# Hybrid encoder: the two banks of attention values change their readers, and transposes change their order

## The chip, the cores and the metric

The kernel runs on one core of one Trainium2 chip, as one program. The metric is device time in microseconds, the median of several executions; the kernel before takes 2034.8 us (three runs, 2034.26 to 2035.8).

## The reference

Two layers over x of 1024 positions by 1024 columns, both in float32. Layer A is dilated attention (16 heads of 64; three groups with window and dilation (128, 1), (512, 4), (2048, 16), merged by softmax denominators, a SiLU gate). Layer B is a bidirectional state-space mixer. Only layer A matters here:

```python
scores = jnp.einsum('bdhnqe,bdhnke->bdhnqk', qs, kb) / math.sqrt(dh)
scores = jnp.where(valid, scores + alibi, -jnp.inf)
m = jnp.max(scores, axis=-1, keepdims=True)
p = jnp.exp(scores - m)
z = jnp.sum(p, axis=-1, keepdims=True)
o = jnp.einsum('bdhnqk,bdhnke->bdhnqe', p, vb) / z      # per dilation group
lse = (m + jnp.log(z))[..., 0]
wts = jax.nn.softmax(jnp.stack(lses, axis=-1), axis=-1)  # merge of the three groups
o = jnp.einsum('bshg,bshgd->bshd', wts, jnp.stack(outs, axis=3))
y = o.reshape(bsz, s, A_WIDTH) * jax.nn.silu(gate)
```

The kernel keeps numerators apart from the weights: values are products of the unnormalised p, and the weights of the merge (`shares`) hold the division.

## The kernel before

Each engine has a program of its own, written out in order, and they meet at counting semaphores. The attention phase works on eight pairs of heads (j = 0 to 7). For a pair there are ten tiles of 128 projection columns; two tiles make a unit, computed by seven products instead of eight (a Strassen-like scheme whose forms of the weights ScalarE rounds, L1059 `round_form`, and GpSimd completes by a low part, L584). Each product is 12 matmuls of 512 columns into one bank (L699). VectorE adds the products up (`first_sums`, `second_sums`, L1467 to L1498), and ScalarE takes the results to SBUF.

Between the halves of the units lie the ten stretches of a pair, one for each duo d of score units (0 to 9). TensorE's `stretch(j, d)` issues the values of duo d - 1 (L852), the scores of duo d + 1 (L766), for d = 0, 3 and 8 eight transposes of new values (`new_v`, L785), and two groups of transposes of probabilities (`new_probs`, L776), of four or three blocks each. At d = 9 the statistics follow (L798), which SyncE sends through DRAM to be merged.

Transposes go into two banks of PSUM, `tp[0]` and `tp[1]`, in turn: an event waits until the event two before it has been taken out by VectorE (`t_free`). A duo's values are two products of half the keys each, which land in two banks that must be added: `op` (the second bank of `po`) and the bank of `tp` whose turn it is; so the values are an event ("x") in the row of transposes. ScalarE copies the first (`numerators`, L1144: from `op` to `num`), and VectorE adds the second to it there (`join_values`, L1446; for the last two duos it copies it beside it, L1452). Since "x" holds one of the two banks, the event behind the next one waits for VectorE's addition.

VectorE's `duo(d)` holds: the join of duo d - 1, at odd d a sum of the third product (`sum_of_third`, L1480), copies of transposed values, copies of transposed probabilities (L1424), the maxima of the scores of duo d + 1 (`tops`, L1403), then the sums of the projection. In the sums of duos 5, 6 and 7 it also weighs rows of the next conditioning matrix (`weigh_next`, L1558 and L1561). At the first duo of the next pair `shares` (L1535 to L1539), five dependent operations on 32 partitions, stand between the copies of values and those of probabilities. ScalarE's step of a duo copies numerators, evacuates tiles, rounds forms and takes exponentials (`softmax`, L1120). GpSimd works through the forms of the weights unit by unit (L603, L605, L613, L616, L620, and L584). The last pair has its own order (`T_LAST`, `last_pair`).

Of the kernel before, what the change touches and what calls it, by code (L numbers as in the profile page):

```python
# [118 lines left out]
def attention_phase(nc, io, keep):  # L119
# [7 lines left out]
    with ExitStack() as ctx:  # L127
# [173 lines left out]
        first_half_in, first_moved = sem("first_half_in"), sem("first_moved")  # L301
# [9 lines left out]
        def t_events(early=False):  # L311
            out = []
            for d in range(DUOS):
                if d:
                    out += [("x", d - 1)]
                v_events = [("v", V_AT[d], 0), ("v", V_AT[d], 1)] if d in V_AT else []
                p_events = [("p", 2 * d), ("p", 2 * d + 1)]
                out += p_events + v_events if d == 8 and early else v_events + p_events
                if d == 8 and early:
                    out += [("e", 0), ("e", 1)]  # L320
                if d == 9:

                    x = ("x", DUOS - 1)
                    out += [("s", 0), x, ("s", 1)] if early else [("s", 0), ("s", 1), x]
            return out
# [5 lines left out]
        T0 = 0  # L331

# [12 lines left out]
        def programs(block, after):  # L345
# [4 lines left out]
            def _(sp):  # L350
# [129 lines left out]
                def until_next_rows(j):  # L480

                    n = 5 * j + 4
                    load_x_tile(n)
                    load_y_tile(n)
                    store_y(j)
                    sp.wait_ge(t_full, T0 + NT * j + T_AT[("x", 3)] + 1)
                    load_next(j, range(3))
# [94 lines left out]
            def _(pool):  # L582
# [40 lines left out]
                def weigh(j, g):  # L623
                    dst = sums if g == 0 else wide
                    pool.wait_ge(wide_in[min(g, 1)], (32 * j + 32, 64 * j + 32, 64 * j + 64)[g])
                    pool.wait_ge(t_free, T0 + NT * j + T_AT[("x", (3, 7, 9)[g])] + 3)
                    if g == 0:
                        pool.wait_ge(first_moved, j + 1)
                    elif g == 2:
                        pool.wait_ge(first_half_in, DUOS * j + DUOS)  # L630
# [61 lines left out]
            def _(pe):  # L692
# [11 lines left out]
                def first_half(n, after_second=None):  # L704
# [6 lines left out]
                    product(n, 0, b0)  # L711
                    pe.wait_ge(w_ready, FORMS * n + 2)
# [12 lines left out]
                    product(n, 2, b2)  # L725
                    fourth_product(n)
# [7 lines left out]
                def second_half(n, between=None):  # L734
# [3 lines left out]
                    product(n, 4, b0)  # L738
                    pe.wait_ge(w_ready, FORMS * n + 6)
# [90 lines left out]
                def values(j, d, at, par):  # L830
# [24 lines left out]
                    last.then_inc(t_full, 1)  # L855
# [78 lines left out]
                def duo_values(j, d, table):  # L934
                    n = table[("x", d)]
                    values(j, d, NT * j + n, n % 2)

                def stretch(j, d, table):
# [9 lines left out]
                    new_v(j, d, table)  # L948
# [6 lines left out]
                def pair(j):  # L955

                    for d in range(DUOS):
                        n = 5 * j + (FIRST_UNITS + d // 2)
                        stretch(j, d, T_AT)
                        if d == DUOS - 1:  # L960
                            new_stats(j, T_AT)
                            second_half(n)
                        elif d % 2:
                            second_half(n)
                        else:
                            first_half(n)

                def last_pair(j):
# [5 lines left out]
                    stretch(j, 0, T_LAST)  # L974
                    first_half(a)
# [3 lines left out]
                    first_half(b, after_second=at(3))  # L979
# [27 lines left out]
                for m in range(1, 4):  # L1007
# [3 lines left out]
                    elif m == 2:  # L1011
                        pe.wait_ge(t_free, T0 + NT * (PAIRS - 1) + (T_LAST[("x", DUOS - 1)] + 3))
# [3 lines left out]
                    if m == 2:  # L1016
                        out_products(m, most[:-1])
                        pe.wait_ge(n_used, KT * PAIRS)
# [22 lines left out]
            def _(act):  # L1041
# [83 lines left out]
                def numerators(j, d):  # L1125

                    g, n0, nt = duo_of(d)
                    act.wait_ge(t_full, T0 + NT * j + (T_LAST if j == PAIRS - 1 else T_AT)[("x", d)] + 1)
# [4 lines left out]
                    if d == 0:  # L1133
                        dst, src = first_place, op[:, 0:2 * P]
                    elif g == 0:
                        dst = num[:, 0, :].rearrange("p (r n i) -> p r n i", r=16, n=8)[:, :, n0:n0 + 2]
                        src = op[:, 0:2 * P].rearrange("p (n r i) -> p r n i", n=2, r=16)
                    elif g == 1:
                        dst = num[:, 1, :].rearrange("p (a r b i) -> p a r b i", a=4, r=4, b=2)[:, :, d - 4]
                        src = op[:, 0:2 * P].rearrange("p (b a i) -> p a b i", b=2, a=4)  # L1140
                    else:
                        dst = num[:, 2, HALF * (d - 8):HALF * (d - 7)].rearrange("p (t s c) -> p s t c", t=4, s=2)[:, 0]
                        src = op[:, 0:4 * HD].rearrange("p (t c) -> p t c", t=4)
                    put(dst, src).then_inc(first_half_in, 1)  # L1144

                def first_values(j):

                    act.wait_ge(t_free, T0 + NT * j + T_AT[("x", 0)] + 3)
# [150 lines left out]
                a, b, c = LAST_UNITS  # L1299
                round_form(a, 5)  # L1300
                numerators(j, 0)
# [34 lines left out]
                round_form(c, 4)  # L1336
                round_form(c, 5)
                numerators(j, 6)
# [54 lines left out]
            def _(dve):  # L1393
# [36 lines left out]
                def join_values(j, d, table):  # L1430

                    g, n0, nt = duo_of(d)
                    n = table[("x", d)]
                    src = tp[:, n % 2, 0:2 * P]
                    dve.wait_ge(t_full, T0 + NT * j + n + 1)
                    if g < 2:
                        dve.wait_ge(first_half_in, DUOS * j + d + 1)
# [9 lines left out]
                    else:  # L1447
                        dve.wait_ge(num_used, 3 * j + 3)
                        if d == 9:
                            dve.wait_ge(n_used, KT * j + IN_NUM)  # L1450
# [2262 lines left out]
```

## Time and profile before

| | |
|---|---|
| median of three runs | 2034.8 us |
| profiled execution | 2039.31 us, span 2037.4 us |
| mean granted clock of TensorE | 0.993 |
| TensorE busy | 1951.9 us, 96% |
| VectorE busy | 1336.6 us, 66% |
| GpSimd busy | 1271.5 us, 62% |
| ScalarE busy | 1057.7 us, 52% |
| attention phase | up to about 1200 us, a full pair some 133 us |

Engines are PE (TensorE matmul), PEld (its weight loads), DVE (VectorE), ACT (ScalarE), POOL (GpSimd), SP (SyncE). A busy time counts an instruction from its start to its end; matmuls overlap, so that of PE says little of how well it is used, and where it waits is read from the idle time ahead of an instruction and from what released it. In a row of the timeline, "[2.16 <-DVE num L1446]" is the engine's idle time ahead of it and the releaser.

### The profile page before, as it was taken

The page shows a single profiled execution, that of the slowest core. Times are in us where ns is not written, and L with a number is a line of the kernel's source. Part 1 is how long each engine was busy: PE and PEld are TensorE (multiplying, and loading weights), DVE is VectorE, ACT ScalarE, POOL GpSimd, SP SyncE. Part 2 cuts the span into 40 slices and gives each one's busy share as a digit, 9 for nine tenths or more (in the row PEclk, how much of TensorE's full clock was granted, in tenths as well). Part 3 has the DMA queues.
Part 4 walks back from the last instruction along what each step waited for, and adds up shares of the span by engine and source line. Part 5 has one row for each costly group of instructions (what it writes and reads, how often), then busy time and mean ns, then how long its engine had stood idle before and what let it go on. Part 6 is the DMA issues. An engine that isn't in the chain of part 4 may idle for free.

```text
span 2037.4 us, 34018 instructions
## 1 busy us (share of the span) xinstructions
PE 1951.9 (96%) x12487; PEld 1543.8 (76%) x12487; DVE 1336.6 (66%) x2659; ACT 1057.7 (52%) x2586; POOL 1271.5 (62%) x841
## 2 busy tenths in 40 slices
PE   7999999999999999999999999899999999999998
PEld 4777777777777777777777877688778778777887
DVE  7547556476565564655657776698598498487553
ACT  5454554555545445455455255575575575575320
POOL 0566775857758668677576355376476476586572
PEclk8999999999999999999999999999999999999999
DMA  9111221222212222122125433565365355376431
GB/s 303 43 58 58 76 93 55 80 68 76 83 55 77 91 55 78 58 76 84 55 85 198 152 119 55 144 186 145 127 183 151 122 179 150 124 195 229 176 124 42
DMA packets 117605, 229.50 MB, mean 113 GB/s; under 512 B 22465, under 2 KB 55873, under 8 KB 117441
## 3 DMA queue, kind: packets, MB, share of 16 engines
q1 hardware_dynamic: 117440, 227.32, 36.3%
q8 instruction: 101, 1.65, 0.3%
q14 instruction: 64, 0.52, 0.1%
HBM read 199.42 MB, written 27.86 MB: 112 GB/s over the span
## 4 chain that ended last, share of the span: by engine, by line
PE 70%; DVE 13%; issue 5%; ACT 3%; DMA 3%; POOL 3%; SPq 3%; DVEq 0%; ACTq 0%; POOLq 0%
PE pp L699 25%; PE pp_s L2592 15%; PE po L699 8%; PE tp L776 3%; PE po L852 2%; PE sp_ L766 2%; DVE stage_s L3272 2%; PE pp_s L2796 2%; PE yo_p L2796 2%; DVE spare L1561 2%; PE st_p L2609 2%; PE st_p L2796 1%; PE fill L2796 1%; DVE vv L3193 1%; PE yo_p L2624 1%
## 5 line engine op out<-in xcount | busy, mean ns | idle before, releaser
L699 PE MATMUL pp<-h_forms_hi,w_f 128*128 128x512 f32 x1576 | 517.5, 397 | 1.5 <-POOL w_f L584 1.5
L699 PEld LDWEIGHTS pp<-h_forms_hi,w_f 128*128 128x128 f32 x1576 | 298.0, 189 | 64.9 <-POOL w_f L584 4.2
L699 PE MATMUL pp<-h_forms_lo,w_f 128*128 128x512 f32 x788 | 308.5, 391 | 0.0
L584 POOL TENSOR_TENSOR w_f<-w_raw,w_f 128x512 fp32r<-128x512 f32 x154 | 199.2, 1312 | 157.4 <-ACT w_f L1059 157.2
L2592 PE MATMUL pp_s<-h_hi,w_hi_s 128*128 128x512 f32 x624 | 269.6, 432 | 5.3 <-DVE stage_s L3272 2.7
L1120 ACT ACTIVATE prob<-prob,mz 128x256 f32<-128x256 f32 (+2 forms) x384 | 170.0, 444 | 196.0 <-DVE mz L1403 195.3
L2592 PE MATMUL pp_s<-h_hi,w_lo_s 128*128 128x512 f32 x624 | 244.9, 392 | 0.0
L2592 PE MATMUL pp_s<-h_lo,w_hi_s 128*128 128x512 f32 x624 | 244.1, 391 | 0.0
L699 PE MATMUL po<-h_forms_hi,w_f 128*128 128x512 f32 x632 | 208.3, 390 | 0.0
L584 POOL TENSOR_TENSOR w_f<-w_f_raw,w_f 128x512 fp32r<-128x512 f32 x117 | 152.3, 1301 | 88.2 <-ACT w_f L1059 85.2
L699 PEld LDWEIGHTS pp<-h_forms_lo,w_f 128*128 128x128 f32 x788 | 149.3, 190 | 28.7
L3272 DVE SCALAR_TENSOR_TENSOR stage_s<-pp_s,gconv,stage_s 128x512 f32<-128x512 f32 (+2 forms) x184 | 137.9, 749 | 26.0 <-ACT stage_s L2866 20.4
L2592 PEld LDWEIGHTS pp_s<-h_hi,w_hi_s 128*128 128x128 f32 x624 | 117.6, 188 | 49.2 <-issue 18.2
L1059 ACT ACTIVATE w_f<-w_f_raw 128x512 fp32r<-128x512 f32 x118 | 74.8, 634 | 129.6 <-POOL w_f_raw L620 92.0
L2592 PEld LDWEIGHTS pp_s<-h_lo,w_hi_s 128*128 128x128 f32 x624 | 117.9, 189 | 31.1 <-issue 10.1
L2489 POOL TENSOR_TENSOR vv<-rw,vv 128x1024 f32<-128x1024 f32 x32 | 76.7, 2398 | 101.4 <-DVE vv L3193 98.7
L2191 POOL TENSOR_TENSOR w_lo_s<-w_raw_s,w_hi_s 128x1024 fp32r<-128x1024 f32 x40 | 99.9, 2498 | 62.6 <-ACT w_hi_s L2201 62.5
L699 PEld LDWEIGHTS po<-h_forms_hi,w_f 128*128 128x128 f32 x632 | 118.8, 188 | 24.7
L2592 PEld LDWEIGHTS pp_s<-h_hi,w_lo_s 128*128 128x128 f32 x624 | 117.4, 188 | 26.3
L1403 DVE CUSTOM_DVE_ANT_0 prob<-sp_,bias,slope 128x256 f32<-128x256 f32 (+2 forms) x384 | 135.4, 410 | 1.5 <-DVE slope L1700 1.5
L1059 ACT ACTIVATE w_f<-w_raw 128x512 fp32r<-128x512 f32 x158 | 94.7, 624 | 61.6 <-PE pp L699 59.0
L699 PE MATMUL po<-h_forms_lo,w_f 128*128 128x512 f32 x316 | 123.0, 389 | 0.0
(572 smaller groups left out, 4489.3 us busy)
## 6 DMA issues: line engine op xcount, KB each, us to landing
w_raw<-in_a_w SPq DMA_DIRECT2D x80, 512.0 KB, 3.3
rw<-cum_rows SPq DMA_DIRECT2D x32, 1024.0 KB, 5.9
w_raw_s<-in_b_w SPq DMA_DIRECT2D x40, 512.0 KB, 4.3
ew<-exp_rows SPq DMA_DIRECT2D x64, 256.0 KB, 7.0
v<-in_ada_w SPq DMA_DIRECT2D x48, 256.0 KB, 3.3
qk<-merge_rows SPq DMA_DIRECT2D x42, 256.0 KB, 4.3
yT_b<-trunk SPq DMA_DIRECT2D x32, 256.0 KB, 2.6
stage_s<-yT_b SPq DMA_DIRECT2D x14, 512.0 KB, 5.0
```

The costliest lines, as they stand in the source:

```text
L584: return nc.gpsimd.tensor_tensor(out, x, hi.bitcast(F32), ALU.subtract)
L699: last = nc.tensor.matmul(bank, w[:, b], h[:, b], start=b == 0 and t == 0, stop=b == KS - 1 and t == 2)
L766: last = nc.tensor.matmul(sp_[cols, h, c:c + w], q[rows, P * n + HD * part:P * n + HD * part + HD], kT[g][rows, k0:k0 + w], start=True, st ...
L776: last = nc.tensor.transpose(tp[:, par, c * P:(c + 1) * P], prob[:, u % 2, c * P:(c + 1) * P], ident[:])
L1059: return nc.scalar.activation(dst, src, ACT.Copy, **kw)
L1120: last = nc.scalar.activation(prob[:, u % 2, c:c + w], prob[:, u % 2, c:c + w], ACT.Exp, scale=-1.0, bias=mz[:, m:m + 1], accum_out=mz[:, ...
L1403: last = nc.vector.tensor_tensor_reduce(out=prob[:, u % 2, c:c + w], in0=sp_[:, u % 2, c:c + w], in1=bias[:, c0:c0 + w], scale=slope[:, h: ...
L2191: nc.gpsimd.tensor_tensor(flat(w_lo[:, slot]), flat(w_raw[:]), flat(w_hi[:, slot]).bitcast(F32), ALU.subtract).then_inc(S["lo_done"], 1)
L2489: nc.gpsimd.tensor_tensor(flat(vv[:, c % 2]), flat(rw[:, c % 2, 1]), flat(vv[:, c % 2]), ALU.mult).then_inc(S["wx_done"], 1)
L2592: last = nc.tensor.matmul(out, w[:, slot, k, :], of_h(h, k, half), start=(k == 0 and n == 0), stop=(k == KT - 1 and n == 2))
L2796: ins = nc.tensor.matmul(acc(m, half), y, w[:, half * HALF:(half + 1) * HALF], start=(k == 0 and i == 0), stop=(k == KO - 1 and i == 2))
L3272: ins = nc.vector.scalar_tensor_tensor(out, src[:, a - 2 + k - half * HALF:b - 2 + k - half * HALF], w[:, k:k + 1], out, ALU.mult, ALU.add)
```

## The change

The second bank, that of `tp`, is now read by ScalarE, which copies it at once (`x_out`); VectorE adds the first, `op`, to it later (`x_joined`). The values are no event any more: they have counters of their own (`x_full`, `x_out`, `x_joined`), and they use the `tp` bank of the last event of their duo. An odd unit's transposes of probabilities wait for ScalarE's copy. TensorE's transposes of values stand behind those of probabilities, and VectorE's join and copies of values behind its `tops`; `shares` stands first in its duo. ScalarE's copy stands ahead of the rounding in odd steps. The sum of the third product stands in `first_sums`. In the second phase two semaphores are reused, with their starting counts.

```diff
         def t_events(early=False):
             for d in range(DUOS):
-                if d:
-                    out += [("x", d - 1)]
-                v_events = [("v", V_AT[d], 0), ("v", V_AT[d], 1)] if d in V_AT else []
-                p_events = [("p", 2 * d), ("p", 2 * d + 1)]
-                out += p_events + v_events if d == 8 and early else v_events + p_events
+                out += [("p", 2 * d), ("p", 2 * d + 1)]
+                if d in V_AT:
+                    out += [("v", V_AT[d], 0), ("v", V_AT[d], 1)]
...
+        def last_event(table, d):
+            return table[("v", V_AT[d], 1)] if d in V_AT else table[("p", 2 * d + 1)]
+        def second_bank(table, d):
+            return (last_event(table, d) + 2) % 2 if d < DUOS - 1 else table[("p", 2 * d + 1)] % 2
...
                 def transpose_probs(j, u, at, par):
                     pe.wait_ge(p_ready, UNITS * j + (u + 1))
                     pe.wait_ge(t_free, T0 + at + 1)
+                    if u % 2 and (j or u > 1):
+                        pe.wait_ge(x_out, DUOS * j + u // 2)
...
                 def values(j, d, at, par):
-                    pe.wait_ge(t_free, T0 + at + 2)
+                    pe.wait_ge(t_free, T0 + at + 3)
                     if j or d:
-                        pe.wait_ge(first_half_in, DUOS * j + d)
+                        pe.wait_ge(x_joined, DUOS * j + d)
...
                 def stretch(j, d, table):
-                    new_v(j, d, table)
                     new_probs(j, d, table)
                 def pair(j):
                         stretch(j, d, T_AT)
+                        new_v(j, d, T_AT)
...
                 def numerators(j, d):
-                    act.wait_ge(t_full, T0 + NT * j + (T_LAST if j == PAIRS - 1 else T_AT)[("x", d)] + 1)
+                    act.wait_ge(x_full, DUOS * j + d + 1)
+                    src = tp[:, second_bank(T_LAST if j == PAIRS - 1 else T_AT, d), 0:2 * P]
-                    put(dst, src).then_inc(first_half_in, 1)
+                    put(dst, src).then_inc(x_out, 1)
...
                 def odd_step(j, n, kinds, numerators_of, softmax_of):
+                    numerators_of()
                     round_form(n, 5)
-                    numerators_of()
...
-                def join_values(j, d, table):
+                def join_values(j, d):
-                    src = tp[:, n % 2, 0:2 * P]
-                    dve.wait_ge(t_full, T0 + NT * j + n + 1)
+                    src = op[:, 0:2 * P]
+                    dve.wait_ge(x_out, DUOS * j + d + 1)
-                    ins.then_inc(t_free, 1)
+                    ins.then_inc(x_joined, 1)
...
+                def duo(ch, j, d, beside=None):
+                    if beside:
+                        beside()
+                    event(j, ("p", 2 * d), T_AT)
+                    event(j, ("p", 2 * d + 1), T_AT)
+                    if d < DUOS - 1:
+                        tops(j, 2 * d + 2)
+                        tops(j, 2 * d + 3)
+                    joined(j, d)
+                    new_v(j, d, T_AT)
...
-                    duo(ch, j + 1, 0, T_AT, False, lambda: shares(ch, j))
+                    duo(ch, j + 1, 0, lambda: shares(ch, j))
```

## Rows read from the trace of the kernel before

**Rows 1.** Waits of TensorE, whole run: us in total, times, longest us.
```profile
PE tp L776 <- DVE num L1446: 15.4, 8, 2.2
...
PE pp L699 <- POOL w_f L584: 1.5, 3, 0.8
```

**Rows 2.** Timeline of TensorE, stretches 5, 6, 7: start us, us, instructions.
```profile
543.28 1.06 PE L776 MATMUL tp<-ident,prob 128*128 128x128 f32 x6
...
553.93 0.55 PE L776 MATMUL tp<-ident,prob 128*128 128x128 f32 x3
556.64 0.88 PE L776 MATMUL tp<-ident,prob 128*128 128x128 f32 x3 [2.16 <-DVE num L1446]
...
571.25 0.87 PE L776 MATMUL tp<-ident,prob 128*128 128x128 f32 x6
```

**Rows 3.** Timeline of VectorE and of ScalarE, stretch 6.
```profile
556.08 0.41 DVE L1446 TENSOR_TENSOR num<-tp,num 128x256 f32<-128x256 f32 x1
...
553.41 0.38 ACT L1059 ACTIVATE num<-po 128x256 f32<-128x256 f32 x1 [0.99 <-PE tp L852]
```

**Rows 4.** Chain of waits (start us, us, what), and windows (clock follows POOL).
```profile
557.51 6.69 PE pp L699 x24
...
572.12 5.50 PE pp L699 x24
...
692.22 7.10 PE pp L699 x24
...
557.00:560.00 3.00, 3.00 (x10) 2.42 (x9) 1.90 (x9) 1.88 (x7) 1.28 (x1) 0.50 0.18 62
```

**Rows 5.** Timeline of TensorE and ScalarE, stretches 3 and 8.
```profile
517.12 1.17 PE L785 MATMUL tp<-ident,vT 128*128 128x128 f32 x8
518.86 1.22 PE L776 MATMUL tp<-ident,prob 128*128 128x128 f32 x8 [0.57 <-DVE v L1424]
...
585.62 0.63 PE L776 MATMUL tp<-ident,prob 128*128 128x128 f32 x4 [0.28 <-DVE v L1424]
...
583.05 0.39 ACT L1059 ACTIVATE num<-po 128x256 f32<-128x256 f32 x1
```

**Rows 6.** Timeline of VectorE and TensorE, stretch 0 of the fifth pair.
```profile
610.70 0.68 DVE L1498 TENSOR_TENSOR po<-po,temps 128x512 f32<-128x512 f32 x1
...
613.12 0.95 DVE L1535 TENSOR_TENSOR cz<-cz 32x192 f32<-32x192 f32 x1
614.10 1.20 DVE L1536 TENSOR_TENSOR cm<-cz 32x64 f32<-32x64 f32 x1
...
616.44 1.27 DVE L1424 COPY probT<-tp 128x512 f32<-128x512 f32 x2
...
610.86 0.66 PE L785 MATMUL tp<-ident,vT 128*128 128x128 f32 x4
...
613.35 0.63 PE L776 MATMUL tp<-ident,prob 128*128 128x128 f32 x4 [0.28 <-DVE v L1424]
```

**Rows 7.** Timeline of VectorE behind the last pair, `shares`.
```profile
1121.97 0.34 DVE L1535 TENSOR_TENSOR cz<-cz 32x192 f32<-32x192 f32 x1 [0.43 <-ACT cz L1156]
...
1122.60 0.21 DVE L1537 TENSOR_TENSOR cm<-cm,cz 32x64 f32<-32x64 f32 x1
...
1123.70 0.73 DVE L1561 SCALAR_TENSOR_TENSOR spare<-v,cond,spare 128x512 f32<-128x512 f32 x1
```

**Rows 8.** Timeline of GpSimd, stretch 0 of the fifth pair.
```profile
611.24 1.27 POOL L603 TENSOR_TENSOR w_f_raw<-w_raw 128x512 f32<-128x512 f32 x1 [1.18 <-DMA w_raw<-in_a_w]
612.59 1.27 POOL L605 TENSOR_TENSOR w_raw<-w_raw 128x512 f32<-128x512 f32 x1
613.82 1.41 POOL L584 TENSOR_TENSOR w_f<-w_f_raw,w_f 128x512 fp32r<-128x512 f32 x1
```

**Rows 9.** Timeline of TensorE and GpSimd, stretch 0 of the second pair.
```profile
213.03 1.33 PE L776 MATMUL tp<-ident,prob 128*128 128x128 f32 x8 [0.17 <-DVE v L1424]
...
213.93 1.31 POOL L584 TENSOR_TENSOR w_f<-w_f_raw,w_f 128x512 fp32r<-128x512 f32 x1 [0.29 <-ACT w_f L1059]
```

More of the change, by code:

```diff
@@ L321, in t_events @@
                 if d == 9:
-                    x = ("x", DUOS - 1)
-                    out += [("s", 0), x, ("s", 1)] if early else [("s", 0), ("s", 1), x]
+                    out += [("s", 0), ("s", 1)]
             return out
@@ L732, in fourth_product, with second_half @@
                     product(n, 3, b0)
-                def second_half(n, between=None):
+                def second_half(n, after_first=None, between=None):
                     pe.wait_ge(w_ready, FORMS * n + 5)
@@ L854, in values @@
                                                         probT[keys, h, c0:c0 + w], start=first, stop=final)
-                    last.then_inc(t_full, 1)
+                    last.then_inc(x_full, 1)
                 pe.wait_ge(ones_set, 2)
@@ L934, in duo_values @@
                 def duo_values(j, d, table):
-                    n = table[("x", d)]
-                    values(j, d, NT * j + n, n % 2)
+                    values(j, d, NT * j + last_event(table, d), second_bank(table, d))
                 def stretch(j, d, table):
@@ L1676, in _, with joined, new_v @@
                 second_sums(1)
-                def duo(ch, j, d, table, last_pair, beside=None, third=None):
+                def joined(j, d):
                     if d:
-                        join_values(j, d - 1, table)
+                        join_values(j, d - 1)
                     elif j:
-                        join_values(j - 1, DUOS - 1, T_AT)
-                    if third is not None:
-                        sum_of_third(third)
+                        join_values(j - 1, DUOS - 1)
+                def new_v(j, d, table):
                     if d in V_AT:
@@ L1714, in next_rows @@
                         weigh_next(j, NEXT_AT[d])
-                duo(ch0, 0, 0, T_AT, False)
+                duo(ch0, 0, 0)
                 first_sums(FIRST_UNITS)
@@ L1724, in _ @@
                             gate_columns()
-                        duo(ch, j, d, T_AT, False, None, n if d % 2 else None)
+                        duo(ch, j, d)
                         if d == 8:
@@ L1748, in _, with third, sixth @@
                 a, b, c = LAST_UNITS
-                def at(d):
-                    return lambda: duo(ch, j, d, T_LAST, True)
-                def at_six():
-                    duo(ch, j, 6, T_LAST, True)
+                def third():
+                    last_duo(j, 3)
+                    new_v(j, 3, T_LAST)
+                def sixth():
+                    last_duo(j, 6)
                     weigh_next(j, (0, 1, 2))
-                duo(ch, j, 1, T_LAST, True, None, a)
+                last_duo(j, 1)
                 second_sums(a)
-                duo(ch, j, 2, T_LAST, True)
-                first_sums(b, at(3))
-                duo(ch, j, 4, T_LAST, True, None, b)
-                second_sums(b, before_last=at(5))
-                first_sums(c, at_six)
-                duo(ch, j, 7, T_LAST, True, None, c)
-                second_sums(c, lambda: y_rest(0))
-                join_values(j, 7, T_LAST)
-                event(j, ("p", 16), T_LAST)
-                event(j, ("p", 17), T_LAST)
-                tops(j, 18)
-                tops(j, 19)
-                for half in range(2):
-                    event(j, ("v", 2, half), T_LAST)
+                last_duo(j, 2)
+                first_sums(b, third)
+                last_duo(j, 4)
+                second_sums(b, before_last=lambda: last_duo(j, 5))
+                first_sums(c, sixth)
+                last_duo(j, 7)
+                second_sums(c, lambda: y_rest(0))
+                last_duo(j, 8)
+                new_v(j, 8, T_LAST)
                 event(j, ("e", 0), T_LAST)
-                duo(ch, j, 9, T_LAST, True)
+                last_duo(j, 9)
+                event(j, ("s", 0), T_LAST)
                 y_rest(1)
                 weigh_next(j, (3, 4, 5))
-                join_values(j, DUOS - 1, T_LAST)
+                join_values(j, DUOS - 1)
                 silu(j, PP_FREE_END - 3, 0)
```

92 lines of the change are left out of this document (44 added, 48 removed).

## The prediction

> **What bounds the kernel now.** Read the waits of TensorE first. In the attention phase its work is fixed, and each idle stretch lengthens the run. The longest of its waits is that of the transposes of probabilities (L776) for VectorE's second-bank addition (L1446), 15.4 us in eight cases [rows 1]. The order of time then shows where: a head pair has ten stretches, 0 to 9 (values of the last duo, scores of the next, transposes of the present one), each between halves of a projection unit, and the long wait lies in stretch 6 of the seven full pairs. In stretch 7 six transposes take 0.87 us, in stretch 5 1.06, in stretch 6 the second three start only at 556.64 after an idle 2.16 [rows 2]. The reader is to see why: VectorE was late (it weighs rows of the next conditioning matrix first), so its addition ran at 556.08, though ScalarE had its own copy ready at 553.41 + 0.38 = 553.79 [rows 3]. The chain of waits shows the aftermath: the 24 products behind stretch 7 take 5.50, behind stretch 6 6.69 and in the next pair 7.10, and between 557 and 560 the granted clock is 0.50, which is the lower level of 1.2 GHz [rows 4]. In the other five pairs the clock held.
>
> **The change part by part.** Times below are for one pair; a full pair occurs seven times. The sum is made against the profiled execution (2039.3 us, span 2037.4) and then moved to the median of the runs, 2034.8, which lies 4.5 lower; a difference is the same against both.
>
> *Stretch 6.* Odd transposes now need ScalarE's copy, which is done before they are due. The recorded wait of 2.16 goes, in seven pairs 15.1; with the restart it would be 3.59 - 0.87 = 2.7 at most here. I take the wait alone, since the weights of the unit behind it follow VectorE's late sum and not TensorE, and can eat the rest. Two losses of clock, 1.19 and 1.60, go with it: 2.8.
>
> *Stretches 4 and 5.* What separates 1.06 from 0.87 is the same addition: 0.19 each, 14 times, 2.7.
>
> *Stretch 3.* Before: values, then probabilities with 0.57 idle, end 518.86 + 1.22 = 520.08 [rows 5]. After: eight transposes of probabilities from 517.12 without a stop, then those of values, each behind a copy of VectorE. Two copies take 1.27 [rows 6] from 517.75 on, to 519.05; with 0.15 to start (556.49 to 556.64 in rows 2 and 3) and four transposes of 0.63 the end is 519.83. Gain 0.25, in all 1.7.
>
> *Stretch 8.* Here ScalarE is late itself: its copy ends at 583.05 + 0.39 = 583.44 and before that no odd transpose can start. After: 583.44 + 0.15, transposes 0.63, copy 0.65, 0.15, transposes 0.63, 585.7. Before: 585.62 + 0.63 = 586.25 [rows 5]. Gain 0.5, in all 3.8.
>
> *Stretch 0 of the next pair: what the change adds.* VectorE's duo begins with the five small operations of the merge weights (`shares`), which stood behind the copies of values and now stand ahead of those of probabilities. TensorE's transposes of values need the copies of probabilities, so they wait for `shares`; before, nothing on TensorE did. Queued behind the waiting transposes are all four products of the projection. VectorE ends its sum at 610.70 + 0.68 = 611.38 [rows 6] and `shares` can begin; the last transposes end the time of two copies, 0.15 and 0.63 after `shares`, 2.05 in all. Before they end at 613.35 + 0.63 = 613.98.
> How long `shares` takes is the open price. Undisturbed it is 1.73, 1121.97 to 1123.70 [rows 7]. End 611.3 + 1.7 + 2.05 = 615.1, a loss of 1.1: the lower bound, 7.7 in seven pairs. In stretch 0 it took 3.32 [rows 6], and GpSimd's operations beside it [rows 8] show why: the first two operations, 0.95 and 1.20 where rows 7 have 0.34 and under 0.3, end at 614.07 and 615.30, each just behind the end of an operation of GpSimd (613.86 and 615.23). An operation of VectorE on two operands in SBUF that meets one of GpSimd is held until that ends, one for each. From 611.4 on GpSimd has three in a row, to 615.23 (rows 8). So the first is held to 612.5, the second to 613.9, the third to 615.3; what follows the third takes 0.9 (from 1122.60 to 1123.70 less the third's own 0.2) and `shares` ends at 616.2, where it ended before, though it began 1.7 earlier. TensorE then ends at 618.2, a loss of 4.3. In the three earlier pairs GpSimd leaves a short gap, the third operation slips into it, and only the last is held, to 213.93 + 1.31 + 0.2 = 215.4; end 217.5 against 213.03 + 1.33 = 214.36, loss 3.1 [rows 9]. Upper bound: `shares` ends where it ended before, at 616.44: a loss of 4.5, in seven pairs 31.5. I take 3.1 three times and 4.1 four times (a little under 4.3, since GpSimd's three need not all be met): 25.7. Of the bounds this is nearest to rows 8, which show what GpSimd does at that moment whatever VectorE does.
> [...]
>
> *The clock at stretch 0.* TensorE now idles from the end of eight transposes of probabilities (610.86 + 1.17 = 612.0, by rows 5 and 6) to the first copy behind `shares`, 616.2 + 0.65 + 0.15 = 617.0: near 5, and about a microsecond less in the early pairs. Waits of 2.16 cost the clock twice in seven; these are near double. I take six of seven at 1.4 (the mean of 1.19 and 1.60): 8.4. Bounds 0 and 7 x 1.6 = 11.2.
>
> *Edits at no cost.* ScalarE's copy has the same form from another bank. Its place ahead of a rounding in odd halves delays that by up to 0.38; the rounded weights are due one product later, 5.50 / 2 = 2.75, which hides it (without that cover 0.4 each, some 11 in all). The second-bank addition behind the score maxima is needed a stretch later. The sum of the third product moves forward into time in which VectorE waits. The maxima come earlier, so ScalarE's exponentials do, and with TensorE later in stretch 0 the 1.5 that the products waited for GpSimd's weights [rows 1] goes. SyncE's wait is for the same matmul under another counter, and no DMA moves. In the last pair the stretches 3 to 6 shed what little they wait: 0.9 (0.3 left of the 15.4, and three times 0.19). The second phase is untouched.
>
> **Sum.** Gains 15.1 + 2.8 + 2.7 + 1.7 + 3.8 + 1.5 + 0.9 = 28.5. Losses 25.7 + 8.4 = 34.1. Net 5.6 slower: 2044.9 for a profiled execution, 2040.4 for the median.
>
> **Rivals.**
> *B, faster: `shares` keeps its length.* If it takes what it took, 2.7 to 3.3, it ends near 614.6 and the loss is 2.1 to 2.7, about 17 in seven; TensorE idles some 3 and loses its clock about three times, 4.2. 28.5 - 17 - 4.2 = 7 faster, 2027.5. For it: `shares` was held only twice, each time by chance of meeting. Against: three operations of GpSimd stand in a row just there. It decides from a length of `shares` under 3.5: 28.5 - 8.4 = 20.1 is 2.9 a pair, 1.8 above the lower bound, and 1.73 + 1.8 = 3.5.
> *C, faster: `shares` runs freely.* Loss 7.7, idle 1.6, clock kept: 20.8 faster, 2014. It needs GpSimd idle at that moment; rows 8 say it is not, unless its data comes later.
> *D, slower still: stretch 6 gives nothing.* TensorE arrives 2.2 earlier, but the weights of its third and fourth product come by VectorE's late sum, ScalarE's evacuation, rounding and GpSimd, none of which is earlier. If they are late by all of it, 15.1 goes: 2055; by half, 2048. Against: before, TensorE had no wait of note for weights there (1.5 in the whole run, rows 1).
> *E: it does not do what it says.* Odd transposes wait for ScalarE as long as they did for VectorE, and stretch 0 has cover that I miss: no difference, 2035.
>
> **How the numbers follow.** The forecast 0.52, its own range 2034 to 2047 (the 3.1 to 4.5 of stretch 0 and three to seven losses of clock); B 0.22, C 0.08, D 0.10, E 0.08. The range from 2024 to 2049 takes in the forecast, B but for its edge, E and the half of D. Under 0.2% (4.1 us) a difference cannot be told from none here. Faster: C and four fifths of B, 0.26. Same: E, a fifth of the forecast, the rest of B, 0.22. Slower: 0.52.
>
> **What would show it.** Right: in stretch 6 six transposes in about 0.9 and no granted 0.50 behind; in stretch 0 of seven pairs an idle TensorE of 3.5 to 5 ahead of the first transposes of values, released by VectorE's copy of probabilities, `shares` directly ahead of that copy and over 4 long, 0.50 behind it; stretch 8 shorter by 0.5. Wrong: `shares` under 3.5; the clock kept at 1.00 in stretch 0; products behind stretch 6 that wait for w_f.

## The result, and the profile after

The changed kernel takes 2042.05 us (five runs, 2039.31 to 2045.18) against 2035.8 (2034.26 to 2036.28) for the one before beside it: ratio 1.0033, 95% interval 1.0018 to 1.0048, so slower by 0.3%, which is clear of the noise. The profiled execution has a span of 2040.2 us, 2.8 above that of before. Up to the first products of the second phase it was 5.7 behind (1207.72 against 1201.99); the second phase, untouched, gave back 2.9, most of it where the profiled execution of before had a granted clock of 0.98 between 1294 and 1394 and this one 1.00.

Lines have moved: transposes of probabilities are L787, of values L796, products L702, VectorE's copies L1434, `shares` L1537 to L1541, GpSimd's forms L608, L610 and L589. Pairs are counted from one; a full pair ends with stretch 0 of the next, so stretch 0 below is that of the second to the eighth pair. First the waits of TensorE over the whole run (us in total, times, longest).

```profile
PE tp L796 <- DVE probT L1434: 33.8, 22, 4.5
PE tp L787 <- ACT num L1068: 7.6, 9, 1.0
```

The 15.4 of [rows 1] are gone, and a wait twice as large has taken their place. To see where, the length of each stretch (from the first matmul of its values to that of the next stretch) is added up over the seven full pairs.

| stretch | before | after | difference | predicted |
|---|---|---|---|---|
| 3 | 89.4 | 88.0 | -1.4 | -1.7 |
| 4 and 5 | 169.7 | 167.1 | -2.7 | -2.7 |
| 6 | 111.9 | 93.5 | -18.4 | -17.9 (15.1 and 2.8) |
| 7 | 74.8 | 75.9 | +1.0 | 0 |
| 8 | 118.2 | 113.9 | -4.3 | -3.8 |
| 0 of the next pair | 110.3 | 142.9 | +32.6 | +32.6 (25.7 + 8.4 - 1.5) |
| 1, 2 and 9 | 260.8 | 260.8 | 0 | 0 |

With 1.0 less in the last pair (0.9 predicted) and 0.1 ahead of the first this is the 5.7. The gains show in the timeline of TensorE, stretches 3, 6 and 8 of the fourth pair:

```profile
521.97 1.09 PE L787 MATMUL tp<-ident,prob 128*128 128x128 f32 x8
523.50 1.23 PE L796 MATMUL tp<-ident,vT 128*128 128x128 f32 x8 [0.44 <-DVE probT L1434]
...
558.16 0.88 PE L787 MATMUL tp<-ident,prob 128*128 128x128 f32 x6
...
584.19 0.63 PE L787 MATMUL tp<-ident,prob 128*128 128x128 f32 x4 [0.95 <-ACT num L1068]
584.65 0.60 PE L796 MATMUL tp<-ident,vT 128*128 128x128 f32 x4
585.69 0.63 PE L796 MATMUL tp<-ident,vT 128*128 128x128 f32 x4 [0.44 <-DVE probT L1434]
```

The six transposes of stretch 6 run through in 0.88, with none of the 2.16 of [rows 2]; in stretch 3 the idle 0.57 of [rows 5] is 0.44; in stretch 8 ScalarE's copy is what is late. The chain of waits has the products behind these stretches and behind stretch 0 of the fifth pair:

```profile
559.03 5.47 PE pp L702 x24
...
572.64 5.62 PE pp L702 x24
...
617.53 6.02 PE pp L702 x24
```

The 6.69 of [rows 4] is 5.47, but the 24 products behind stretch 7 take 5.62 where [rows 4] has 5.50: in all seven pairs stretch 7 is 0.12 to 0.16 longer. Its first product starts 0.05 behind the end of the low part that GpSimd makes of its weights:

```profile
571.17 1.28 POOL L589 TENSOR_TENSOR w_f<-w_f_raw,w_f 128x512 fp32r<-128x512 f32 x1 [0.74 <-ACT w_f L1068]
...
572.51 0.50 PE L702 MATMUL pp<-h_forms_hi,w_f 128*128 128x512 f32 x1
```

The loss is in stretch 0 of the fifth pair. VectorE, GpSimd and TensorE there:

```profile
611.13 0.82 DVE L1537 TENSOR_TENSOR cz<-cz 32x192 f32<-32x192 f32 x1
611.98 1.18 DVE L1538 TENSOR_TENSOR cm<-cz 32x64 f32<-32x64 f32 x1
613.19 0.21 DVE L1539 TENSOR_TENSOR cm<-cm,cz 32x64 f32<-32x64 f32 x1
613.44 0.54 DVE L1540 RECIPROCAL cm<-cm 32x64 f32<-32x64 f32 x1
614.01 0.82 DVE L1541 TENSOR_TENSOR cz<-cz,cm 32x192 f32<-32x192 f32 x1
614.77 1.27 DVE L1434 COPY probT<-tp 128x512 f32<-128x512 f32 x2
```

```profile
610.37 1.37 POOL L608 TENSOR_TENSOR w_f_raw<-w_raw 128x512 f32<-128x512 f32 x1 [0.23 <-DMA w_raw<-in_a_w]
611.82 1.27 POOL L610 TENSOR_TENSOR w_raw<-w_raw 128x512 f32<-128x512 f32 x1
613.37 1.26 POOL L589 TENSOR_TENSOR w_f<-w_f_raw,w_f 128x512 fp32r<-128x512 f32 x1 [0.29 <-ACT w_f L1068]
```

```profile
610.94 1.09 PE L787 MATMUL tp<-ident,prob 128*128 128x128 f32 x8
615.59 1.94 PE L796 MATMUL tp<-ident,vT 128*128 128x128 f32 x8 [3.56 <-DVE probT L1434]
```

`shares` begins 2.0 earlier than in [rows 6] and takes 3.71 instead of 3.40 (each to its own end; to the start of the copy behind it, as the prediction counts, 3.64 instead of 3.32). Its first, second and fifth operation end at 611.95, 613.16 and 614.83, each 0.07 to 0.21 behind an end of GpSimd (611.74, 613.09, 614.63). The third slips into the gap between two of them, and the reciprocal runs its 0.54 while GpSimd's third is at work. TensorE idles 3.56, and its eight transposes of values then take 1.94 where eight at the full clock take 1.23 (stretch 3 above). The granted clock is in the windows of the fifth and of the third pair (bounds and length; busy time and instructions of PE, PEld, DVE, ACT and POOL; granted clock, where 1.00 is 2.4 GHz and 0.50 is 1.2 GHz; DMA share and GB/s):

```profile
612.00:615.00 3.00, 0.03 (x1) 0.00 (x0) 2.90 (x5) 1.23 (x3) 2.34 (x2) 1.00 0.00 0
617.00:620.00 3.00, 3.00 (x13) 2.47 (x12) 2.18 (x7) 1.95 (x8) 0.00 (x0) 0.74 0.79 201
...
347.00:350.00 3.00, 2.92 (x11) 2.76 (x12) 3.00 (x11) 1.63 (x7) 0.00 (x0) 0.50 0.29 92
```

TensorE idles 3.55 to 4.51 in the seven pairs, and in all of them it fell to the lower level (1.2 GHz) behind that idle time: the granted clock over the transposes of values is 0.50 in six pairs and 0.56 in the fourth, and the 48 products take 11.8 to 13.2, where they take 11.2 at the full clock.

### The profile page after: what moved, and what is told of

Same layout as the page of the kernel before. It is cut to its first block, busy times and chain, and to the rows that moved or that the text cites. A ratio compares the mean times of both kernels' runs of the same rounds, so it can differ in the third digit from the quotient of the medians.

```text
span 2040.2 us, 33939 instructions
## 1 busy us (share of the span) xinstructions
PE 1952.8 (96%) x12487; PEld 1553.2 (76%) x12487; DVE 1339.9 (66%) x2659; ACT 1056.1 (52%) x2586; POOL 1273.1 (62%) x841
## 4 chain that ended last, share of the span: by engine, by line
PE 72%; DVE 13%; issue 4%; DMA 3%; ACT 3%; SPq 3%; POOL 2%; DVEq 0%; ACTq 0%; POOLq 0%
PE pp L702 25%; PE pp_s L2601 15%; PE po L702 9%; PE tp L787 3%; PE po L863 3%; PE sp_ L775 2%; DVE stage_s L3281 2%; PE yo_p L2805 2%; PE pp_s L2805 2%; PE st_p L2618 1%; PE tp L796 1%; PE st_p L2805 1%; PE fill L2805 1%; DVE vv L3202 1%; PE yo_p L2633 1%
## 5 line engine op out<-in xcount | busy, mean ns | idle before, releaser
L702 PE MATMUL pp<-h_forms_hi,w_f 128*128 128x512 f32 x1576 | 521.7, 400 | 0.0
L702 PEld LDWEIGHTS pp<-h_forms_hi,w_f 128*128 128x128 f32 x1576 | 300.7, 191 | 65.0 <-POOL w_f L589 2.5
L702 PE MATMUL pp<-h_forms_lo,w_f 128*128 128x512 f32 x788 | 310.2, 394 | 0.0
L589 POOL TENSOR_TENSOR w_f<-w_raw,w_f 128x512 fp32r<-128x512 f32 x154 | 199.5, 1313 | 157.6 <-ACT w_f L1068 157.5
L702 PE MATMUL po<-h_forms_hi,w_f 128*128 128x512 f32 x632 | 208.7, 390 | 0.0
L589 POOL TENSOR_TENSOR w_f<-w_f_raw,w_f 128x512 fp32r<-128x512 f32 x117 | 153.9, 1316 | 72.5 <-ACT w_f L1068 72.5
L702 PEld LDWEIGHTS pp<-h_forms_lo,w_f 128*128 128x128 f32 x788 | 150.7, 191 | 29.0
L2601 PEld LDWEIGHTS pp_s<-h_hi,w_hi_s 128*128 128x128 f32 x624 | 117.5, 188 | 48.8 <-issue 18.3
L1434 DVE COPY probT<-tp 128x512 f32<-128x512 f32 (+1 forms) x160 | 95.1, 631 | 68.6 <-PE tp L787 67.9
L702 PEld LDWEIGHTS po<-h_forms_hi,w_f 128*128 128x128 f32 x632 | 118.9, 188 | 24.7
L702 PE MATMUL po<-h_forms_lo,w_f 128*128 128x512 f32 x316 | 123.2, 390 | 0.0
```

The lines of the kernel that those rows point to most:

```text
L589: return nc.gpsimd.tensor_tensor(out, x, hi.bitcast(F32), ALU.subtract)
L702: last = nc.tensor.matmul(bank, w[:, b], h[:, b], start=b == 0 and t == 0, stop=b == KS - 1 and t == 2)
L1434: nc.vector.tensor_copy(dst, src).then_inc(t_free, 2 if ev[0] == "e" else 1)
L2601: last = nc.tensor.matmul(out, w[:, slot, k, :], of_h(h, k, half), start=(k == 0 and n == 0), stop=(k == KT - 1 and n == 2))
```

## Experiments

Theory: the gains belong to the exchange of banks; the loss comes from the place of `shares` ahead of the copies of probabilities, one part as idle time of TensorE, the other as clock, and `shares` is as long as it is because GpSimd's operations hold VectorE's. Rivals: the new order of the transposes costs by itself; the products run long for want of weights; `shares` is long by itself. Ratios are to the kernel before, run on the same chip.

**1. `shares` behind the copies.**

```diff
 def duo(ch, j, d, beside=None):
-    if beside:
-        beside()
     event(j, ("p", 2 * d), T_AT)
     event(j, ("p", 2 * d + 1), T_AT)
+    if beside:
+        beside()
```

> The changed kernel with one edit: in duo 0 the merge weights (shares) stand behind the two copies of probabilities, ahead of the score maxima. Theory (shares ahead of those copies stalls TensorE, and the stall costs the clock): in the changed kernel transposes and products of stretch 0 took 19.5 to 21.8 in the seven pairs, 142.9 together; without the stall they take 4.0 + 11.2 = 15.2 each, 106.4 together, so 36 less: 2042 - 36 = about 2006, value transposes of stretch 0 start about 0.4 behind those of probabilities, no granted 0.50 behind them. Rival (transposes of values behind those of probabilities cost it by themselves, since each needs a copy of VectorE): the wait ahead of them stays over 2, time over 2025.

Measured: 2003.27 us, ratio 0.9843 (0.983 to 0.9857). Stretch 0 adds up to 105.9 instead of 142.9. TensorE in the fifth pair:

```profile
593.99 1.09 PE L787 MATMUL tp<-ident,prob 128*128 128x128 f32 x8
595.52 1.23 PE L796 MATMUL tp<-ident,vT 128*128 128x128 f32 x8 [0.44 <-ACT qT L1068]
```

and the window behind it:

```profile
597.00:600.00 3.00, 3.00 (x14) 2.44 (x14) 2.90 (x9) 0.16 (x1) 1.08 (x2) 1.00 0.04 10
```

Moving five small operations behind two copies turns the loss into a gain of 1.6%. The order of the transposes is that of the changed kernel, so it does not cost by itself.

**2. The place of `shares` alone, in the kernel before.**

```diff
 def duo(ch, j, d, table, last_pair, beside=None, third=None):
+    if beside:
+        beside()
     if d:
         join_values(j, d - 1, table)
...
         event(j, ("v", V_AT[d], half), table)
-    if beside:
-        beside()
```

> The kernel before with one edit: shares stands at the head of duo 0, ahead of VectorE's addition of the last duo and of the copies of values; the order of the transposes stays as before (values, then probabilities). Theory (the place of shares alone is the loss): the transposes of probabilities now wait for the copies of values behind shares, about 3.5 to 4 a pair, and the clock falls in most pairs, about 1 each: 7 x 4.7 = 33 slower, about 2068. Rival (it is the order of the transposes): the same as before, 2033 to 2039.

Measured: 2072.33 us, ratio 1.0178 (1.0164 to 1.0193). Stretch 0 adds up to 145.0, 34.6 more than before, and the other nine stretches to 1.3 more. TensorE in the fourth pair now waits within the values, behind the same `shares` of 3.69:

```profile
488.25 0.66 PE L785 MATMUL tp<-ident,vT 128*128 128x128 f32 x4
492.61 1.09 PE L785 MATMUL tp<-ident,vT 128*128 128x128 f32 x4 [3.70 <-DVE num L1452]
```

The place of `shares` costs about as much in the old order of the transposes (34.6) as in the new (142.9 - 105.9 = 37.0 against run 1).

**3. The clock apart from the wait.**

```diff
+def fill(n, count):
...
+    w, h = form(n, 0, 0), hs[0][:, PRODUCTS[0]]
+    for b in range(count):
+        nc.tensor.matmul(b0, w[:, b % KS], h[:, b % KS], start=True, stop=True)
...
     stretch(j, d, T_AT)
+    if j and d == 0:
+        fill(n, 9)
     new_v(j, d, T_AT)
...
     stretch(j, 0, T_LAST)
+    fill(a, 9)
     new_v(j, 0, T_LAST)
```

> The changed kernel with nine products (128x512) of the next unit's first weights issued once more between the transposes of probabilities and of values of stretch 0, into the bank that the first product then overwrites; they add nothing to the output and fill about 3.5 of the wait. Theory (half of what stretch 0 lost behind the wait is the clock): the value transposes start as late as before (the wait goes on), but take 1.2 instead of 1.94, and the 48 products 11.2 instead of 11.8 to 13.2: 7 x 0.7 + 8.2 = 13 less, about 2029, no granted 0.50. Rival (products run long because their weights come late): the products stay at 11.8 to 13.2, time 2038 to 2044.

Measured: 2028.27 us, ratio 0.9961 (0.9947 to 0.9974), 13.8 below the changed kernel. Timeline of TensorE in the fifth pair, and windows:

```profile
610.05 2.33 PE L966 MATMUL pp<-h_forms_hi,w_f 128*128 128x512 f32 x9
613.91 1.23 PE L796 MATMUL tp<-ident,vT 128*128 128x128 f32 x8 [1.53 <-DVE probT L1445]
```

```profile
612.00:615.00 3.00, 1.47 (x11) 0.94 (x10) 2.97 (x7) 0.00 (x0) 0.95 (x1) 1.00 0.05 8
615.00:618.00 3.00, 3.00 (x16) 2.47 (x15) 2.59 (x10) 2.08 (x8) 0.00 (x0) 1.00 0.69 175
```

The nine products took 2.33 and not the 3.5 of the expectation, but in six of the seven pairs that was enough: the values are as late as before, and their transposes take 1.23 and the products 11.15. In the third, where `shares` took 4.59, the clock fell and stretch 0 took 20.58 instead of 18.3. Work that computes nothing pays here because it holds the clock; the weights were not late.

**4. The exchange of banks alone.**

```diff
-                out += [("p", 2 * d), ("p", 2 * d + 1)]
-                if d in V_AT:
-                    out += [("v", V_AT[d], 0), ("v", V_AT[d], 1)]
+                out += p_events + v_events if d == 8 and early else v_events + p_events
...
 def duo(ch, j, d, beside=None):
+    new_v(j, d, T_AT)
     if beside:
         beside()
     event(j, ("p", 2 * d), T_AT)
```

> The changed kernel with the new order undone: values are transposed and copied ahead of probabilities in the stretches 0, 3 and 8 again, and shares stands between the two groups of copies as in the kernel before; ScalarE still copies the second bank at once and VectorE adds the first one later. Theory (all of the gain belongs to the exchange of banks, all of the loss to the place of shares): stretch 6 keeps its 18.4, 4 and 5 their 2.7, 3 and 8 their 5.6, less 1.0 in stretch 7, and stretch 0 takes 15.3 to 16.5 as before: 2035.8 - 26 = about 2010. Rival (the gain in stretch 6 needs the new order too, or VectorE's later addition costs elsewhere): above 2025.

Measured: 2009.49 us, ratio 0.987 (0.9857 to 0.9884). Stretch 6 adds up to 93.5, 4 and 5 to 167.1, 3 and 8 to 88.0 and 114.0, all as in the changed kernel, and stretch 0 to 108.8, 1.5 below the kernel before. The whole gain belongs to the exchange with the edits that this run keeps (VectorE's join behind the maxima, ScalarE's copy ahead of the rounding, the sum of the third product); the new order gains nothing of its own in these stretches. Of the 5.8 between its span (2007.4) and that of run 1 (2001.6), 2.9 lie in stretch 0 and 2.3 ahead of the first pair, which no edit touches.

**5. Operations of `shares` with one operand.** One of the four replaced lines is shown.

```diff
-ch.link(nc.vector.tensor_tensor(cm[:], cz[:, 1, 0, :], cz[:, 1, 1, :], ALU.add))
+ch.link(nc.vector.tensor_scalar(cm[:], cz[:, 1, 0, :], 1.0, None, ALU.add))
...
```

> The changed kernel, in which four of the five operations of shares (all but the reciprocal) are replaced by operations of the same shapes with a constant as their second operand, so that each reads one operand in SBUF; what they write are not the merge weights, and the merged values are left wrong. Number and order of the operations, and the links between them, stay. Theory (the operations on two SBUF operands are held by GpSimd's): shares shrinks from 3.64 to about 1.8, the value transposes of stretch 0 start about 1.8 earlier: 7 x 1.8 = 13, and where the clock then holds up to 13 more: 2016 to 2029. Rival (the length is that of the five operations and the links between them): shares stays at 3.4 to 3.7, 2038 to 2045.

Measured: 2039.81 us, ratio 1.0022 (1.0011 to 1.0034): outside the theory's range and inside the rival's. `shares` took 3.61 in the first five of the seven pairs, then 2.88 and 4.53. The fifth pair, and behind it the last pair, where GpSimd has nothing to do:

```profile
610.53 0.72 DVE L1537 TENSOR_SCALAR cz<-cz 32x192 f32<-32x192 f32 x1
611.29 1.25 DVE L1538 TENSOR_SCALAR cm<-cz 32x64 f32<-32x64 f32 x1
...
612.79 0.54 DVE L1540 RECIPROCAL cm<-cm 32x64 f32<-32x64 f32 x1
...
1124.42 0.25 DVE L1537 TENSOR_SCALAR cz<-cz 32x192 f32<-32x192 f32 x1 [0.43 <-ACT cz L1166]
1124.70 0.18 DVE L1538 TENSOR_SCALAR cm<-cz 32x64 f32<-32x64 f32 x1
```

The rival had the time right and the reason wrong: the operations are short by themselves (1.54 for all five in the last pair), yet with GpSimd beside them the same operation takes 1.25 instead of 0.18. So an operation on one operand in SBUF and a constant was held too, and the run could not tell the theory from its rival. The reciprocal took 0.54 wherever it stood.

**6. GpSimd's side cut instead.**

```diff
+at = slice(0, 2) if n > 2 and n % 5 == 2 else slice(0, P)
-nc.gpsimd.tensor_tensor(B12, B12, B11, ALU.subtract).then_inc(p_step, 1)
+nc.gpsimd.tensor_tensor(B12[..., at], B12[..., at], B11[..., at], ALU.subtract
+                        ).then_inc(p_step, 1)
```

> The changed kernel, in which the second of GpSimd's three operations beside shares (the difference of two weight blocks in place, 128x512, 1.27 long) is cut to 8 of its 512 columns in the units that begin at stretch 0; part of those projections is left wrong. The operations of shares are untouched. In the changed kernel GpSimd's three stood at 610.37 to 611.74, 611.82 to 613.09 and 613.37 to 614.63, and the second, third and fifth operation of shares took 1.18, 0.21, 0.83. Theory (an operation of VectorE is held until GpSimd's ends, whatever its own operands): the second operation of shares takes 0.21 instead of 1.18, and shares 2.3 to 2.9 instead of 3.7; the wait of TensorE falls by about 1 a pair, 7, and the clock holds in some pairs: 2024 to 2036. Rival (the length is that of VectorE's own operations and links): shares stays at 3.6, the second operation at 1.2, 2038 to 2045.

Measured: 2029.94 us, ratio 0.9977 (0.9967 to 0.9987). `shares` took 2.27 to 2.34 in the first five of the seven pairs and 3.7 in the last two. VectorE and GpSimd, fifth pair:

```profile
604.72 0.82 DVE L1539 TENSOR_TENSOR cz<-cz 32x192 f32<-32x192 f32 x1
605.57 0.21 DVE L1540 TENSOR_TENSOR cm<-cz 32x64 f32<-32x64 f32 x1
...
606.63 0.35 DVE L1543 TENSOR_TENSOR cz<-cz,cm 32x192 f32<-32x192 f32 x1
```

```profile
604.05 1.27 POOL L608 TENSOR_TENSOR w_f_raw<-w_raw 128x512 f32<-128x512 f32 x1 [0.33 <-DMA w_raw<-in_a_w]
605.40 0.21 POOL L611 TENSOR_TENSOR w_raw<-w_raw 128x8 f32<-128x8 f32 x1
```

An untouched operation of VectorE fell from 1.18 to 0.21 because one of GpSimd was cut from 1.27 to 0.21: the hold is GpSimd's. In the seventh and eighth pair the fifth operation met GpSimd's next one and took 1.36 and 1.41. TensorE's wait fell from 3.55 to 2.11 or 2.18 in the other five, and in two of these the clock held.

**7. The first product ahead of the values, `shares` left where it is.**

```diff
-new_v(j, d, T_AT)
+late = j and d == 0
+if not late:
+    new_v(j, d, T_AT)
...
+if late:
+    first_half(n, after_first=lambda: new_v(j, d, T_AT))
...
-new_v(j, 0, T_LAST)
-first_half(a)
+first_half(a, after_first=lambda: new_v(j, 0, T_LAST))
```

> The changed kernel with shares left where it is, but with the transposes of values of stretch 0 behind the first of the four products (12 matmuls, 2.8 on TensorE) instead of ahead of it. Theory (the loss is TensorE's idle time behind shares and the clock that goes with it): 2.8 of the wait of 3.5 to 5.2 is filled in each of seven pairs, 20, and the clock holds, 13: about 2010. Rival (the wait only moves: VectorE's first sum stands behind the copies of values, so the later products wait for it): 2020 to 2040, with an idle TensorE within the four products.

Measured: 2017.19 us, ratio 0.9908 (0.9889 to 0.9926), between the theory's 2010 and the rival's range. In three pairs stretch 0 took 15.5, and the clock held; in four 18.7 to 19.0. In those four `shares` took 5.3 (3.8 in the three others), since the third operation met GpSimd as well, in the third pair:

```profile
340.18 1.32 DVE L1543 TENSOR_TENSOR cm<-cm,cz 32x64 f32<-32x64 f32 x1
```

There 2.36 were left of the wait, and between 345 and 350 the granted clock was 0.66. Products that wait for VectorE's sums, as the rival has it, are not there. The length of `shares` hangs on where GpSimd happens to stand, and a cover of 2.8 does not do for the bad cases.

**8. Combined: runs 1 and 7, the same in stretches 3 and 8, and an earlier copy of ScalarE.**

```diff
-new_v(j, d, T_AT)
...
-(second_half if d % 2 else first_half)(n)
+(second_half if d % 2 else first_half)(n, after_first=lambda: new_v(j, d, T_AT))
...
 def odd_step(...):
     round_form(n + 1, 1)
+    last_of()             # numerators(j, 7) at d == 7
     second_tile(j, n, kinds, 1)
```

> The changed kernel with shares behind the copies of probabilities (the run at 2003), and besides: in the full pairs the transposes of values stand behind the first of the unit's products in the stretches 0, 3 and 8, and ScalarE's copy of the second bank of duo 7 stands ahead of the evacuation that held it in stretch 8. Theory (what is left of the waits in these stretches is the 0.44 ahead of the value transposes with their slower start, and about 1.0 for ScalarE's copy in stretch 8): 7 x (0.9 + 1.0 + 2.0) = 27 less than 2003: about 1976. Rival (the wait moves to the products, which wait for VectorE's sums behind the copies of values, or to evacuations that ScalarE now does later): 1995 to 2010.

Measured: 1986.93 us, ratio 0.9763 (0.9746 to 0.9779). Stretch 3 gained 5.1 and stretch 8 12.1 over run 1, stretch 0 lost 1.0 (106.9 against 105.9). The time lies between the theory's and the rival's. In stretch 0 the wait moved to the products, as the rival has it: in six cases they wait for weights, 0.95 to 1.09 in three pairs and 0.17 in the others. The granted clock stayed at 1.00 there in all seven. TensorE in the fifth pair, and ScalarE ahead of it:

```profile
593.79 0.50 PE L702 MATMUL pp<-h_forms_hi,w_f 128*128 128x512 f32 x1 [0.95 <-POOL w_f L589]
...
591.77 0.62 ACT L1066 ACTIVATE w_f<-w_f_raw 128x512 fp32r<-128x512 f32 x1
```

ScalarE rounds the fourth weights behind the exponentials, these wait for the maxima, and the maxima stand behind `shares`, which here met GpSimd again and took 3.6 to 4.7.

**9. `shares` last.**

```diff
-duo(ch, j + 1, 0, lambda: shares(ch, j))
-first_sums(5 * j + (FIRST_UNITS + 5))
+duo(ch, j + 1, 0)
+first_sums(5 * j + (FIRST_UNITS + 5), lambda: shares(ch, j))
```

> The combined kernel (1987) with shares moved once more, from behind the copies of probabilities to behind the first two sums of the unit, so that the score maxima, the copies of values and the first sum no longer stand behind it. Theory (in the combined kernel stretch 0 lost 0.95 a pair ahead of the fourth product, because the maxima behind shares held ScalarE's exponentials and with them the rounding of the fourth weights, and in three pairs a clock of 0.50 with it): stretch 0 takes 13.9 instead of 14.8 to 16.1: 7 x 0.9 + 3 = 9 less, about 1978. Rival (the merge weights are now late for the rows that GpSimd multiplies, and its products and sums fall behind): 1985 or more, with GpSimd waiting for the rows.

Measured: 1989.4 us, ratio 0.9772 (0.9759 to 0.9785), in the rival's range. Stretch 0 fell to 101.0, 14.4 to 14.6 in each pair. The theory's 13.9 took 0.95 off every pair, which run 8 lost in three only, and the 3 for a clock of 0.50, which no pair of run 8 shows. Stretch 2 rose from 96.9 to 103.2, and that is the rival: GpSimd now waits for the rows of the merge weights (waits: us in total, times, longest), its forms come late, and TensorE waits for them in stretch 2, 0.27 to 1.39 in four pairs (timeline, fifth pair):

```profile
POOL qk L634 <- DMA qk<-merge_rows: 7.7, 7, 1.4
```

```profile
615.98 0.50 PE L702 MATMUL pp<-h_forms_hi,w_f 128*128 128x512 f32 x1 [1.20 <-POOL w_f L589]
```

`shares` can be too late as well as too early.

**10. The fourth weights ahead of the exponentials.**

```diff
+if early:
+    round_form(n, 3)
 softmax_of()
-round_form(n, 3)
+if not early:
+    round_form(n, 3)
```

> The combined kernel (1987; shares behind the copies of probabilities again) with one edit on ScalarE: in stretch 0 of the pairs behind the first it rounds the fourth weights ahead of the exponentials instead of behind them. Their raw form was ready at 587.90 in the fifth pair of the combined kernel, but ScalarE waited from 585.0 to 589.78 for the maxima and rounded only at 591.77. Theory (the 0.95 ahead of the fourth product and the clock of 0.50 in three pairs hang on that rounding): stretch 0 takes 14.3 to 14.4 instead of 14.8 to 16.1, 5.9 less over seven pairs as in the run with shares last, and stretch 2 stays at 13.85, since the merge weights stay early: 1981. Rival (what ends the wait is VectorE's late first sum, not the rounding): stretch 0 stays, 1986 to 1988.

Measured: 1981.91 us (1981.45 to 1983.44), ratio 0.9741 (0.9728 to 0.9755): the fastest version. Here `early` is set in stretch 0 of all pairs but the first. Stretch 0 adds up to 101.8 and stretch 2 stays at 96.9; the rounding now starts as soon as its raw form is there:

```profile
586.91 0.63 ACT L1066 ACTIVATE w_f<-w_f_raw 128x512 fp32r<-128x512 f32 x1 [2.94 <-POOL w_f_raw L618]
587.93 0.51 ACT L1127 ACTIVATE prob<-prob,mz 128x256 f32<-128x256 f32 x1 [0.38 <-DVE mz L1417]
```

## Why the prediction was right, step by step

*The signs it named.* In stretch 6 the six transposes take 0.88 and no 0.50 follows; stretch 8 is shorter by 0.6; in stretch 0 TensorE idles 3.55 to 4.51, released by VectorE's copy, with the lower clock behind it in all seven pairs. One sign came only in part: `shares` is over 4 long in three pairs and 3.7 in four. Of the signs of being wrong, products behind stretch 6 that wait for weights came too, but their wait was only 0.18 in each pair.

*Stretch 6* was right, 18.4 for 15.1 + 2.8. Rival D was right in a small part: the weights behind it were later than TensorE could now use them, 0.18 within the products of stretch 6 and up to 0.15 in stretch 7, 0.33 of the 2.36 by which the products could start earlier. Stretch 7's 1.0 had no term.

*Stretches 4 and 5, 3 and 8*: 2.7, 1.4 and 4.3 for 2.7, 1.7 and 3.8. Run 4 shows that they come from the exchange of banks.

*Stretch 0, the wait.* The step was right, and its size 3.2 too large. The place of `shares` is the cause (runs 1 and 2), and GpSimd holds it (run 6). Without the 48 products the stretch grew by 27.3 over seven pairs (56.6 from 29.4). Of this 4.8 is the slower clock of the value transposes (1.94 for 1.23 in six pairs, 1.74 in the fourth), which leaves 22.5 for the 25.7. Part of this is which operations are held: the prediction let the third operation be held in the last four pairs and slip through in the three early ones. It was held in the third, the seventh and the eighth (1.30, 1.30 and 1.19) and slipped through in the other four (0.21). In the fifth pair it slipped into a gap of 0.29 between two of GpSimd's: GpSimd's first operation began at 610.37, ahead of `shares`, where [rows 8] have 611.24, and its third had to wait for ScalarE. So GpSimd did not do at that moment what it did before, as the prediction took for granted. `shares` took 3.7 in four pairs and 4.2 to 4.7 in three, where the price of the fifth pair assumed 616.2 - 611.4 = 4.8. It never came under the 3.5 from which rival B decides; 2.3 with GpSimd's operation cut (run 6) gave 2029.9, which is B's side.

*Stretch 0, the clock.* Right in kind, too small in size. Seven pairs lost it, not six, and the transposes of values ran at the lower level too, which had no term. The products stand 8.2 above 7 x 11.16, which is the 8.4; with the 4.8 it makes 13.0, and run 3, which gives the clock back and leaves the wait, gained 13.8 (12.7 in stretch 0 of its profile, where one pair still lost the clock). So 22.5 and 13.0, less the 2.9 that the products of before already had above 11.16 (the 1.5 of GpSimd's weights among it), stand for 25.7 + 8.4 - 1.5. The wait was priced 3.2 too high, the clock 4.6 too low, and the gain in the products 1.4 too low, and these cancel. That the sum agrees to 0.1 is luck; the mechanism is not.

*What holds an operation of `shares`.* The prediction speaks of operations on two operands in SBUF. Run 5 shows that one on one operand and a constant is held as well: 1.25 for 0.18. The Trainium skill, "SBUF — State Buffer", section "Who interferes with whom", frees an operation with one SBUF input only outside a mode that uses two ports, and counts operations with a constant among those that can enter it; run 5 agrees. The price did not hang on it, since `shares` has such operations nowhere else than in that run.

*Edits at no cost*: ScalarE's copy ahead of the rounding cost nothing in stretches 1 and 9 (no change). Without cover its price would be 7 x 5 x 0.38 = 13, not 11. The median, 2042.05 for 2040.4, has the five runs of before 1.0 higher than the three the prediction started from. The prediction's own range begins 2 too high: 3.1 in every pair and three losses of clock make 21.7 + 4.2, 2.6 less than the gains, which is 2032 and not 2034.

## What to carry to other kernels

When an edit reorders one engine, list what stands ahead of the first instruction that TensorE waits for in the new order; here five operations of 32 partitions, harmless in the old place, ate everything that the exchange had won, and moved by two instructions they left a gain of 1.6%. Price a short VectorE operation by what GpSimd does at that moment, not by its own length, and expect the price to vary from pair to pair. Where TensorE must wait, put real work into the gap: the clock that fell behind it cost about half as much again as the wait (13.0 beside 22.5).

## What the hardware showed

- A VectorE operation of 0.21 took up to 1.36, one of 0.35 up to 1.41, when it met GpSimd's of 1.27; where both ends were read, it ended 0.07 to 0.21 behind GpSimd's. An operation with a constant as its second operand was held like one on two operands (1.25 for 0.18); the reciprocal took 0.54 every time, with an operation of GpSimd beside it too.
- A gap of 0.29 between two operations of GpSimd was enough to let one of VectorE through in its 0.21.
- Nine products that compute nothing, 2.33 in an idle stretch of 3.6, kept the granted clock at 1.00 in six of seven pairs and made the kernel 13.8 faster.
